# Three attention slots per half chunk in a decoder trunk's input projection, with the convolution and the chunked MLP three chunks sooner

## The chip, the cores and the metric

The kernel runs on one core of a Trainium2 chip. Five engines work side by side and meet through semaphores: TensorE (PE) multiplies matrices, VectorE (DVE), ScalarE (ACT) and GpSimd (POOL) work elementwise, SyncE (SP) issues most transfers. The metric is the device time of one execution in microseconds. The kernel before takes 2140.6 us (median of three runs, 2139.12 to 2141.13).

## The reference

One layer of a hybrid decoder trunk, for 1024 prompt tokens and 64 sample tokens (8 sequences of 8) that share the weights:

```
xn = rmsnorm(x)
h, cg, bg, q, k, v, r, a, u, vv, ga, gb, gc = split(xn @ w_in)      # 1024 -> 8720 columns
y_a = (bg * conv3(cg * h)) @ proj_a                                # short gated convolution
y_b = (rmsnorm(gla(q, k, v, decay(a))) * silu(r)) @ proj_b         # gated linear attention, 4 heads
y_c = (gelu(u) * mix128(rmsnorm(gelu(vv)))) @ proj_c               # MLP over chunks of 128 tokens
x  += (sigmoid(ga)*y_a + sigmoid(gb)*y_b + sigmoid(gc)*y_c) @ w_out
x  += hier_moe(rmsnorm(x))                                         # 64 experts, two per token
return rmsnorm(x), the new convolution, attention and MLP states
```

Everything is float32. The convolution's new states are returned too: `new_conv_sample` holds two rows of 512 channels for each of the 8 sample sequences.

## The kernel before

The kernel is a chain of phases with barriers between them. The change lies in the first: the input projection, with the attention, the convolution and the MLP's mixing laid between its products. Later phases multiply by `proj_a`, `proj_b` and `proj_c`, by `w_out`, route, and run the experts.

**Chunks, halves, groups.** `w_in` is taken in 34 chunks `w` of 256 columns. Chunks 0 to 9 put tokens on the partitions. Chunks 10 to 33 put columns there: each has two halves `f` of 128 columns, and each half three groups `g` of tokens (384, 384 and 320). A group is 24 products (`f_group`, L1754 to L1756: eight slices of 128 inputs, each as three products of high and low parts). Chunks 12 to 15 are q and k of the four heads, 16 (`W_CONV`) to 21 the convolution's inputs, 22 (`W_GATE`) to 33 the gates.

**The weights' way.** SyncE loads a chunk into one of two buffers `RAW` (`load_w`, L547). ScalarE makes the high part `WH` (`split_w`, L1039), VectorE the low part `WL` (`low_w`, L1307). ScalarE splits chunk `w + 1` at the start of chunk `w`, ahead of that chunk's evacuations (`f_evacuate`, L1074), and the products of a chunk alternate between two PSUM banks. So TensorE can run two groups past an evacuation that is late, and then stands.

**The order of work** is written out in each engine's program; every engine walks over the same chunks, halves and groups and takes what belongs to it.

- *Slots.* The attention's 36 steps (4 heads, 8 tiles of 128 tokens and one of 64) run as a pipeline over 42 slots. In slot `s` TensorE transposes the output of step `s - 3` (`og`, L1821) and the key of step `s`, makes the scores and state updates of step `s - 1` and the output of step `s - 2` (L1851 to L1853). ScalarE copies and takes the root mean square; VectorE masks, updates the state and normalises (L1393, writes `og`). `slot_of(w, f, g)` says which slot follows which group: before, the groups 0 and 1 of each half from chunk 16 on. Slots also hold sample-state updates (L1866, L1399).
- *SyncE, per chunk* `w`: load the weights of chunk `w + 2`; issue the loads of its slots (`load_step`, L575 and L576, for the step two slots ahead, once the output four steps before that one is normalised); then `conv_store`, `conv_load`, `mlp_store`, `mlp_load` where they belong to this chunk. SyncE waits in order, so a wait in one of these holds up the next chunk's weights.
- *The convolution* of 128 channels at a time, four pieces `c`: VectorE computes it in the second half of chunk `W_MLP + 2 + c` (L1421 to L1433). `conv_store` (L618 to L621) writes the result to `zT` and the new states; the sample's states go as two stores of 1024 single floats each (`out_dram<-cps`, L621). `conv_load(c + 1)` (L611 to L614) first waits until all stores of piece `c` have landed, as they share buffers. There is none after the fourth piece.
- *The MLP* likewise: TensorE's mixing (`mix`, L1891) and VectorE's product (L1443 to L1449) in the first half of chunk `W_MLP + 3 + c`, `mlp_store` (L631) and `mlp_load` (L627) on SyncE in the same chunk. It is prepared in chunks `W_MLP` and `W_MLP + 1`, once the attention's stores have landed, since it takes their memory.

`W_MLP` is `W_CONV + NSLOTS // 4`, which is 26. The convolution's pieces fall into chunks 28 to 31, the MLP's into 29 to 32. The last weight load (chunk 33) stands in SyncE's chunk 31, ahead of the fourth `conv_store`.

Of the kernel before, what the change touches and what calls it, by code (L numbers as in the profile page):

```python
# [8 lines left out]
ACT = mybir.ActivationFunctionType  # L9
# [45 lines left out]
def trunk(nc, x_prompt, x_sample, state_conv, state_gla, norm1_g, w_in, conv_w, gla_a2, gla_a_b,  # L55
# [20 lines left out]
    with ctx:  # L76
# [370 lines left out]
        W_QK, W_CONV, W_GATE = 12, 16, 22  # L447
# [2 lines left out]
        NW = NTC + len(F_COL)  # L450
        NSTEP = HEADS * NT
        NSLOTS = NSTEP + 6
        W_MLP = W_CONV + NSLOTS // 4

        def is_qk(w):
            return W_QK <= w < W_CONV
# [39 lines left out]

        def slot_of(w, f, g):

            s = ((w - W_CONV) * 2 + f) * 2 + g
            return s if w >= W_CONV and g < 2 and s < NSLOTS else None  # L500

        def step_rows(i):
            return rows_of(i % NT)
# [23 lines left out]
        def _(sp):  # L527
# [9 lines left out]
            def load_w(w):  # L537
                s = w % 2
                if w >= 2:
                    sp.wait_ge(wl_ready, w - 1)  # L540
                if is_qk(w):
                    h = w - W_QK
                    for i, c in enumerate((C_Q, C_K)):
                        sp.dma_start(RAW[s][:, :, i * P:(i + 1) * P], w_in_v[:, :, c + h * P:c + (h + 1) * P]).then_inc(w_in_s[s], 16)
                else:
                    col = (T_COL + F_COL)[w]
                    sp.dma_start(RAW[s][:, :, 0:width(w)], w_in_v[:, :, col:col + width(w)]).then_inc(w_in_s[s], 16)  # L547
# [12 lines left out]
            def store_qk(h):  # L560
                w = W_QK + h
                sp.wait_ge(ev_d, ev_d_count(w, 0, 2))
                sp.dma_start(gq[h, 0], QK[:, 0, :]).then_inc(q_st, 16)
                sp.wait_ge(ev_d, ev_d_count(w, 1, 2))
                sp.dma_start(gq[h, 1:3].rearrange("a p n -> p a n"), QK[:, 1:3, :]).then_inc(k_st, 16)

            def load_step(i):
                h, j, r = i // NT, i % NT, i % 4
                rows = step_rows(i)
                if i >= 4:  # L570
                    sp.wait_ge(g_n, i - 3)
                if j == 0:
                    sp.wait_ge(q_st, 16 * (h + 1))
                    sp.wait_ge(k_st, 16 * (h + 1))
                sp.dma_start(QKT[r][:, :, 0:rows], gq[h].rearrange("a p n -> p a n")[:, :, j * P:j * P + rows]).then_inc(g_in[r], 16)  # L575
                sp.dma_start(VR[r][0:rows], tokd[:, 0:2048].rearrange("n (a c) -> n a c", a=2)[j * P:j * P + rows, :, h * DV:(h + 1) * DV]).then_inc(g_in[r], 16)  # L576

            def load_sample(h):
                if h:
                    sp.wait_ge(g_ss, 16 * h)  # L580
                sp.dma_start(Sd[:], state_gla[0][:, h].rearrange("s d e -> d s e")).then_inc(g_di, 16)
                sp.dma_start(VS[:], tokd[SEQ:NTOK, h * DV:(h + 1) * DV]).then_inc(g_di, 16)
# [9 lines left out]
            def slot(s):  # L592
                if s >= 2 and is_step(s + 2):
                    load_step(s + 2)
                h, j = s // NT - 1, s % NT
                if h >= 0 and j == 0:
                    store_state(h)
                if h >= 0 and j == 5:
                    store_sample_state(h)
                if 0 <= h < HEADS - 1 and j == 6:  # L600
                    load_sample(h + 1)
# [22 lines left out]
            def mlp_load(c):  # L624
                if c:
                    sp.wait_ge(cm_z, c)
                sp.dma_start(uT, feat[c * P + C_U:(c + 1) * P + C_U, :]).then_inc(cm_u, 16)  # L627

            def mlp_store(c):
                sp.wait_ge(cm_z, c + 1)  # L630
                sp.dma_start(zT[(12 + c) * P:(13 + c) * P, :], zc[:]).then_inc(cm_st, 16)  # L631

            def mlp_prepare():
                sp.wait_ge(cm_wd0, 2)
                sp.dma_start(vvt[:, 0:NFULL, :], tokd[0:SEQ, 2048:2560].rearrange("(t p) c -> p t c", p=P)).then_inc(cm_in, 16)
                sp.dma_start(vvt[0:NDEC, NFULL, :], tokd[SEQ:NTOK, 2048:2560]).then_inc(cm_in, 16)
                sp.dma_start(cmg[:], cm_norm_g[0:1].rearrange("a g c -> a (g c)").to_broadcast([P, CONV_CH])).then_inc(cm_in, 16)
                sp.dma_start(cmb[:].rearrange("p g t -> p (g t)"),
                             cm_b[0:1].rearrange("a g t -> a (g t)").to_broadcast([P, NCH * P])).then_inc(cm_in, 16)
                sp.dma_start(wsn[:], cm_ws[0].rearrange("g t s -> t g s")).then_inc(cm_w, 16)  # L640
                for q in range(DEC_B):
                    sp.dma_start(wsd[q * DEC_T:(q + 1) * DEC_T, :, q * DEC_T:(q + 1) * DEC_T],
                                 cm_ws[0][:, 0:DEC_T, 0:DEC_T].rearrange("g t s -> t g s")).then_inc(cm_w, 16)

            for w in range(W_QK, NW):
                if w + 2 < NW:
                    load_w(w + 2)
                if w == W_CONV - 1:
                    for p in range(2):
                        sp.wait_ge(t_st[p], 32 * (NTC // 2))  # L650
                    for i in range(4):
                        load_step(i)
                if is_qk(w):
                    store_qk(w - W_QK)
                if w == W_CONV:
                    sp.wait_ge(g_c, 1)
                    load_sample(0)
                for f in range(2):
                    for g in range(2):
                        if slot_of(w, f, g) is not None:  # L660
                            slot(slot_of(w, f, g))
                if w == W_MLP:
                    mlp_prepare()
                if w == W_MLP + 1:
                    conv_load(0)
                    mlp_load(0)
                c = w - W_MLP - 2
                if 0 <= c < NCH:
                    conv_store(c)
                    if c + 1 < NCH:  # L670
                        conv_load(c + 1)
                c = w - W_MLP - 3
                if 0 <= c < NCH:
                    mlp_store(c)
                    if c + 1 < NCH:
                        mlp_load(c + 1)
# [123 lines left out]
        def _(pool):  # L800
# [88 lines left out]
            for w, f in f_blocks():  # L889
                if w < W_CONV:  # L890
                    continue
                for g in range(2):
                    s = slot_of(w, f, g)
                    if s is not None and is_step(s - 3):
                        store_out(s - 3)
                if (w, f) == (W_MLP, 1):
                    pool.wait_ge(g_ss, 16 * HEADS)
                    pool.wait_ge(g_sv, 16 * HEADS)
                    for r in range(3):
                        pool.wait_ge(g_st[r], 16 * (NSTEP // 3))  # L900
                    pool.memset(wsd[:], 0.0).then_inc(cm_wd0, 1)
                    pool.memset(vvt[:, NFULL, :], 0.0).then_inc(cm_wd0, 1)
                if (w, f) == (W_MLP + 1, 0):
                    pool.wait_ge(cm_w, 16 * (1 + DEC_B))
                    pool.affine_select(out=wsn[:], in_=wsn[:], compare_op=ALU.is_ge, fill=0.0, base=0,
                                       pattern=[[0, NCH], [-1, P]], channel_multiplier=1).then_inc(cm_wd0, 1)
                    pool.affine_select(out=wsd[:], in_=wsd[:], compare_op=ALU.is_ge, fill=0.0, base=0,
                                       pattern=[[0, NCH], [-1, P]], channel_multiplier=1).then_inc(cm_wd0, 1)
                if (w, f) == (W_MLP + 2, 0):
                    pool.wait_ge(cm_v, 1)  # L910
                    pool.dma_start(chunk_v[0].rearrange("b t c -> (b t) c"), vvt[0:NDEC, NFULL, :]).then_inc(v_st, 16)
                if f == 1:
                    store_f(w)
# [105 lines left out]
        def _(act):  # L1019
# [48 lines left out]
            def f_evacuate(w, f, g):  # L1068
                s, (t0, tn) = w % 2, TG[g]
                act.wait_ge(grp_mm, group(w, f, g) + 1)  # L1070
                if (f, g) == (0, 0) and w >= NTC + 2:
                    act.wait_ge(f_st[s], f_st_count(w - 2))
                func = ACT.Gelu_apprx_tanh if w < W_QK else ACT.Sigmoid if w >= W_MLP else ACT.Copy
                act.activation(OF[s][:, f, t0:t0 + tn], ps[:, bank_of(w, f, g), 0:tn], func).then_inc(ev_a, 1)  # L1074

            def decay_start(h):
# [57 lines left out]
            for w, f in f_blocks():  # L1134
# [21 lines left out]
                for g in range(3):  # L1156
                    if not is_qk(w):
                        f_evacuate(w, f, g)
                    s = slot_of(w, f, g)
# [926 lines left out]
```

## Time and profile before

| | |
|---|---|
| median of the timed runs | 2140.6 us |
| time of the profiled execution | 2129.84 us |
| its span | 2128.2 us |
| TensorE, busy | 1792.4 us, 84% |
| VectorE, ScalarE, GpSimd, busy | 27%, 21%, 11% |
| mean granted TensorE clock | 0.926 |
| first phase ends | 1053 us |

The span goes from the first instruction to the last. The profiled execution is one single run; its time is compared with other profiled executions, and the median with other medians. Times in the rows count from the span's start. Waiting, branching and issuing of transfers don't count as busy.

### The profile page before, as it was taken

The page shows a single profiled execution, that of the slowest core. Times are in us where ns is not written, and L with a number is a line of the kernel's source. Part 1 is how long each engine was busy: PE and PEld are TensorE (multiplying, and loading weights), DVE is VectorE, ACT ScalarE, POOL GpSimd, SP SyncE. Part 2 cuts the span into 40 slices and gives each one's busy share as a digit, 9 for nine tenths or more (in the row PEclk, how much of TensorE's full clock was granted, in tenths as well). Part 3 has the DMA queues.
Part 4 walks back from the last instruction along what each step waited for, and adds up shares of the span by engine and source line. Part 5 has one row for each costly group of instructions (what it writes and reads, how often), then busy time and mean ns, then how long its engine had stood idle before and what let it go on. Part 6 is the DMA issues. An engine that isn't in the chain of part 4 may idle for free.

```text
span 2128.2 us, 28771 instructions
## 1 busy us (share of the span) xinstructions
PE 1792.4 (84%) x11447; PEld 1519.9 (71%) x11447; DVE 584.7 (27%) x835; ACT 443.6 (21%) x776; POOL 235.7 (11%) x340
## 2 busy tenths in 40 slices
PE   6999999999999999976579997960788888888850
PEld 6999999998888889976579995850455455555530
DVE  4101113422332324322053333334111111111125
ACT  5222217322222223210131103210111111111112
POOL 0003300000001000000000000013211111111113
PEclk9999999999999999987889997985899999999975
DMA  4752232353444436546564336433699999999967
GB/s 157 210 138 83 88 98 82 112 164 114 136 154 147 155 103 201 118 125 106 137 227 133 123 112 216 158 141 156 246 399 403 407 405 407 406 410 399 407 245 245
DMA packets 202791, 440.19 MB, mean 207 GB/s; under 512 B 40384, under 2 KB 134464, under 8 KB 178128
## 3 DMA queue, kind: packets, MB, share of 16 engines
q1 hardware_dynamic: 168256, 344.27, 45.8%
q0 software_dynamic: 24208, 77.89, 11.5%
q10 hardware_dynamic: 10240, 16.79, 2.2%
q8 instruction: 65, 1.06, 0.3%
q14 instruction: 22, 0.18, 0.0%
HBM read 349.55 MB, written 97.20 MB: 210 GB/s over the span
## 4 chain that ended last, share of the span: by engine, by line
PE 65%; DMA 21%; DVE 5%; issue 3%; SPq 2%; ACT 2%; POOL 1%; DVEq 1%; POOLq 0%; ACTq 0%; PEldq 0%
PE ps L1754 13%; PE ps L1756 13%; DMA E<-in_exp_w_dram 13%; PE ps L1755 13%; PE ps L1792 8%; PE ps L2012 6%; DMA out_dram<-cps 3%; PE ps L2034 3%; PE ps L2002 2%; PE ps L1841 1%; PE ps L1851 1%; DMA FY<-yb,cix 1%; PE ps L1852 1%; PE ps L1866 1%; DMA sg<-zT 1%
## 5 line engine op out<-in xcount | busy, mean ns | idle before, releaser
L1754 PE MATMUL ps<-XH,WH 128*128 128x384 f32 (+1 forms) x1152 | 383.3, 333 | 1.6 <-ACT OF L1074 1.6
L1755 PE MATMUL ps<-XL,WH 128*128 128x384 f32 (+1 forms) x1152 | 377.3, 328 | 0.0
L1756 PE MATMUL ps<-XH,WL 128*128 128x384 f32 (+1 forms) x1152 | 377.3, 328 | 0.0
L2012 PE MATMUL ps<-E,XT 128*64 128x256 f32 x1024 | 266.8, 420 | 75.2 <-issue 58.9
L2013 PE MATMUL ps<-E,XT 128*64 128x256 f32 x1024 | 268.0, 421 | 0.0
L2012 PEld LDWEIGHTS ps<-E,XT 128*64 128x64 f32 x1024 | 149.7, 151 | 144.3 <-issue 90.6
L1754 PEld LDWEIGHTS ps<-XH,WH 128*128 128x128 f32 x1152 | 216.6, 188 | 18.8 <-issue 16.6
L1755 PEld LDWEIGHTS ps<-XL,WH 128*128 128x128 f32 x1152 | 216.8, 188 | 0.0
L1756 PEld LDWEIGHTS ps<-XH,WL 128*128 128x128 f32 x1152 | 216.6, 188 | 0.0
L1754 PE MATMUL ps<-WH,XH 128*128 128x256 f32 (+1 forms) x720 | 203.3, 282 | 1.8 <-DVE WL L1307 1.8
L1755 PE MATMUL ps<-WL,XH 128*128 128x256 f32 (+1 forms) x720 | 203.2, 282 | 0.0
L1756 PE MATMUL ps<-WH,XL 128*128 128x256 f32 (+1 forms) x720 | 203.2, 282 | 0.0
L1307 DVE TENSOR_TENSOR WL<-RAW,WH 128x2048 fp32r<-128x2048 f32 (+1 forms) x34 | 88.8, 2612 | 322.6 <-ACT WH L1039 322.6
L2013 PEld LDWEIGHTS ps<-E,XT 128*64 128x64 f32 x1024 | 149.8, 151 | 0.0
L1074 ACT ACTIVATE OF<-ps 128x384 f32<-128x384 f32 (+1 forms) x120 | 56.8, 473 | 375.8 <-PE ps L1756 375.6
L1754 PEld LDWEIGHTS ps<-WH,XH 128*128 128x128 f32 x720 | 132.1, 183 | 2.1 <-DVE WL L1307 2.1
L1756 PEld LDWEIGHTS ps<-WH,XL 128*128 128x128 f32 x720 | 132.2, 184 | 0.0
L1755 PEld LDWEIGHTS ps<-WL,XH 128*128 128x128 f32 x720 | 131.5, 183 | 0.0
L2034 PE MATMUL ps<-E,HT 128*64 128x512 f32 x512 | 123.9, 605 | 0.4 <-DVE HT L1697 0.4
L1691 DVE TENSOR_TENSOR hid<-ps,sil 64x256 f32<-64x256 f32 x64 | 26.7, 417 | 351.8 <-ACT sil L1244 351.8
L1792 PE MATMUL ps<-ZH,PH 128*128 128x384 f32 (+1 forms) x384 | 86.5, 334 | 32.7 <-DVE ZL L1480 29.6
L2002 PEld LDWEIGHTS ps<-ident,XG 64*128 64x128 f32 x512 | 61.4, 200 | 73.6 <-issue 73.6
(291 smaller groups left out, 2261.5 us busy)
## 6 DMA issues: line engine op xcount, KB each, us to landing
E<-in_exp_w_dram SPq DMA_DIRECT2D x192, 1024.0 KB
RAW<-in_w_in_dram SPq DMA_DIRECT2D x29, 1024.0 KB, 8.1
feat<-OF POOLq DMA_DIRECT2D x20, 1088.0 KB, 7.6
yb<-YS ACTq DMA_DIRECT2D x128, 128.0 KB
sg<-feat SPq DMA_DIRECT2D x24, 544.0 KB, 5.8
tokd<-OT POOLq DMA_DIRECT2D x10, 1024.0 KB, 6.2
cbuf<-feat SPq DMA_DIRECT2D x16, 544.0 KB, 5.4
yb<-yt POOLq DMA_DIRECT2D x3, 2816.0 KB, 19.4
```

The lines of the kernel that those rows point to most:

```text
L1074: act.activation(OF[s][:, f, t0:t0 + tn], ps[:, bank_of(w, f, g), 0:tn], func).then_inc(ev_a, 1)
L1307: dve.tensor_tensor(WL[s][:, :, 0:wd], RAW[s][:, :, 0:wd], WH[s][:, :, 0:wd].bitcast(F32), ALU.subtract).then_inc(wl_ready, 1)
L1691: dve.tensor_tensor(hid[:], ps[0:BR, 2 + st.b, 0:DE], sil[:], ALU.mult).then_inc(h_ready, 1)
L1754: pe.matmul(out, hi, mhi, start=start, stop=False)
L1755: pe.matmul(out, hi, mlo, start=False, stop=False)
L1756: return pe.matmul(out, lo, mhi, start=False, stop=stop)
L1792: last = pe.matmul(ps[:, 3 * f + g, 0:tn], w[:, k, :], x[:, k, t0:t0 + tn], start=(k == 0 and i == 0), stop=(k == nk - 1 and i == 2))
L1841: pe.matmul(ps[:, 4 + b, 0:DV], ket[i % 3][lo:lo + CHUNK, :], VR[r][lo:lo + CHUNK, 0, :], start=True, stop=True).then_inc(g_u, 1)
L2002: last = pe.transpose(xgp[:, k, :], xg[:, k, :], ident[0:BR, 0:BR])
L2012: pe.matmul(ps[0:BR, 2 + b, 0:DE], XT[b][:, k, :], E1[s][:, 1, k, :], start=(k == 0), stop=(k == KD - 1))
L2013: last = pe.matmul(ps[BR:P, 2 + b, 0:DE], XT[b][:, k, :], E1[s][:, 0, k, :], start=(k == 0), stop=(k == KD - 1))
L2034: last = pe.matmul(ps[i * BR:(i + 1) * BR, 5 + b, :], HT[:, k, :], E2[s][:, k, i * 512:(i + 1) * 512], start=(k == 0), stop=(k == 1))
```

## The change

`slot_of` gives a slot to each of the three groups of a half, so chunks 16 to 22 hold all 42 slots, six each. `W_MLP` becomes `W_CONV + NSLOTS // 6`, which is 23: the MLP's preparation, the convolution and the MLP stand three chunks sooner in every engine's program. The convolution's pieces fall into chunks 25 to 28, the MLP's into 26 to 29. SyncE and GpSimd walk over three groups per half. The evacuation's function, which hung on `W_MLP`, is written so that it stays as it was: sigmoid from chunk 26 on.

```diff
-        W_MLP = W_CONV + NSLOTS // 4
+        W_MLP = W_CONV + NSLOTS // 6
...
         def slot_of(w, f, g):
-            s = ((w - W_CONV) * 2 + f) * 2 + g
-            return s if w >= W_CONV and g < 2 and s < NSLOTS else None
+            s = ((w - W_CONV) * 2 + f) * 3 + g
+            return s if w >= W_CONV and s < NSLOTS else None
...
                 for f in range(2):                                  # SyncE
-                    for g in range(2):
+                    for g in range(3):
                         if slot_of(w, f, g) is not None:
                             slot(slot_of(w, f, g))
...
-                for g in range(2):                                  # GpSimd
+                for g in range(3):
                     s = slot_of(w, f, g)
...
-                func = ACT.Gelu_apprx_tanh if w < W_QK else ACT.Sigmoid if w >= W_MLP else ACT.Copy
+                func = ACT.Gelu_apprx_tanh if w < W_QK else ACT.Sigmoid if w >= W_GATE + 4 else ACT.Copy
```

## Rows read from the trace of the kernel before

**Rows 1.** The page, part 1: TensorE's busy time, share of the span, instructions

```profile
PE 1792.4 (84%) x11447; PEld 1519.9 (71%) x11447; DVE 584.7 (27%) x835; ACT 443.6 (21%) x776; POOL 235.7 (11%) x340
```

**Rows 2.** Windows: stretch, its length, busy time (instructions) per engine, clock, DMA share, GB/s

```profile
445.41:825.56 380.15, 379.42 (x2198) 323.85 (x2197) 105.37 (x223) 94.99 (x257) 35.04 (x53) 1.00 0.44 140
```

**Rows 3.** Timeline, ScalarE's evacuations, chunks 16 and 17: start, us, operation [idle before]

```profile
472.18 0.44 ACT L1074 ACTIVATE OF<-ps 128x320 f32<-128x320 f32 x1 [2.86 <-PE ps L1756]
...
476.39 0.49 ACT L1074 ACTIVATE OF<-ps 128x384 f32<-128x384 f32 x1 [1.97 <-PE ps L1756]
...
483.20 0.49 ACT L1074 ACTIVATE OF<-ps 128x384 f32<-128x384 f32 x1 [3.56 <-PE ps L1756]
...
489.30 0.44 ACT L1074 ACTIVATE OF<-ps 128x320 f32<-128x320 f32 x1 [2.85 <-PE ps L1756]
```

**Rows 4.** The chain of waits, 850 to 1000 us: start, us, what

```profile
863.54 26.16 DMA out_dram<-cps
...
906.72 21.63 DMA out_dram<-cps
...
938.71 4.68 DMA cbuf<-feat
...
953.27 25.91 DMA out_dram<-cps
...
987.03 4.36 DMA cbuf<-feat
```

**Rows 5.** Timeline, TensorE after its two standstills

```profile
944.76 3.38 PE L1891 MATMUL ps<-wsT,vvt 128*128 128x128 f32 x16 [14.02 <-DVE zc L1449]
...
992.76 3.78 PE L1891 MATMUL ps<-wsT,vvt 128*128 128x128 f32 x16 [20.79 <-DVE zc L1449]
```

**Rows 6.** Timeline, a slot's last product and VectorE's normalised output

```profile
478.37 0.38 PE L1853 MATMUL ps<-SR,QKT 128*64 128x256 f32 x1
...
479.91 0.48 DVE L1393 SCALAR_TENSOR_TENSOR og<-ps,orc,VR 128x256 f32<-128x256 f32 x1
```

**Rows 7.** DMA issues, 654 to 672 us: KB each, us from issue to landing

```profile
RAW<-in_w_in_dram SPq DMA_DIRECT2D x1, 1024.0 KB, 13.3
...
VR<-tokd SPq DMA_DIRECT2D x1, 256.0 KB, 5.0
```

**Rows 8.** Timeline, SyncE's issues at a chunk's edge and near the phase's end

```profile
653.71 0.36 SPq L575 DMA_DIRECT2D QKT<-gq  x1
...
655.15 0.58 SPq L547 DMA_DIRECT2D RAW<-in_w_in_dram  x1
...
987.51 0.86 SPq L547 DMA_DIRECT2D RAW<-in_w_in_dram  x1
...
1000.32 1.67 SPq L621 DMA_DIRECT2D out_dram<-cps  x2
...
1002.66 0.43 SPq L627 DMA_DIRECT2D cbuf<-feat  x1
```

**Rows 9.** DMA issues, 999 to 1030 us

```profile
cbuf<-feat SPq DMA_DIRECT2D x1, 544.0 KB, 24.9
```

**Rows 10.** Timeline, ScalarE: the weights' split, which waits for their load, and the evacuation

```profile
946.32 1.91 ACT L1039 ACTIVATE WH<-RAW 128x2048 fp32r<-128x2048 f32 x1 [19.31 <-DMA RAW<-in_w_in_dram]
948.14 0.47 ACT L1074 ACTIVATE OF<-ps 128x384 f32<-128x384 f32 x1
...
995.09 1.91 ACT L1039 ACTIVATE WH<-RAW 128x2048 fp32r<-128x2048 f32 x1 [26.85 <-DMA RAW<-in_w_in_dram]
```

**Rows 11.** Timeline, TensorE: the third group of chunk 33 begins

```profile
1027.33 0.31 PE L1754 MATMUL ps<-XH,WH 128*128 128x320 f32 x1
```

**Rows 12.** Windows of 2 us; the granted clock stands third from the end

```profile
934.00:936.00 2.00, 0.00 (x0) 0.00 (x0) 0.00 (x0) 0.00 (x0) 0.00 (x0) 0.50 1.02 416
...
946.00:948.00 2.00, 2.00 (x13) 2.00 (x13) 1.87 (x3) 1.68 (x1) 0.00 (x0) 0.60 0.00 0
...
998.00:1000.00 2.00, 2.00 (x11) 2.00 (x10) 1.93 (x3) 0.00 (x0) 0.00 (x0) 0.80 0.00 0
```

## The prediction

> **What bounds the kernel now.** I read the page first. TensorE is busy for 84% of the span [rows 1], so the question is where it idles and whether the change reaches that place. The change lies in the phase of the input projection, between 445 and 1053 us, which falls into two stretches that behave differently.
>
> The first holds the attention slots, from the first evacuation of chunk 16 to the last of chunk 26. TensorE works for 379.42 of its 380.15 us at full clock [rows 2]. ScalarE's evacuations give the price of the pieces: two of them stand one product group apart, plus a slot if one lies between. From 472.18 to 476.39 (a group of 384 columns, no slot) it is 4.21 us; from 476.39 to 483.20 (the same group and a slot) 6.81, so a slot costs TensorE 2.60; from 483.20 to 489.30 (a group of 320 columns and a slot) 6.10, so that group costs about 3.50 [rows 3]. The slot at 476.2 has two groups between it and the slot ahead of it, the slot at 483.0 one; both cost the same. The longer pause buys nothing there.
>
> In the second stretch, from chunk 28 on, the chain of waits sets the pace. The convolution of each 128 channels ends in two stores of single floats (`out_dram<-cps`), which take 26.16, 21.63 and 25.91 us in the chain [rows 4]. SyncE waits for them before it loads the next channels, and the weights of a later chunk stand behind that wait in its program. TensorE stands still twice, for 14.02 and 20.79 us, each time until the chunked MLP's VectorE result is there [rows 5].
>
> **The change, part by part.** *The slots.* All 42 stay, with the same instructions; chunks 16 to 22 carry six each where chunks 16 to 26 carried four (and two). TensorE's work in them is moved, not removed: 0 us. What can change is a wait. A new pause of one 320-column group, 3.50 us, now lies between the slot after group 1 and the one after group 2. What has to fit in it: the slot's last product starts at 478.37 and takes 0.38, and VectorE's normalised output, which the next slot transposes first, is complete at 479.91 + 0.48 = 480.39, thus 1.64 us after the slot [rows 6]. 1.86 us are left. At the chunk's edge ScalarE's high part of the weights and VectorE's low part come behind the slot's own work in program order, so they do not delay it.
>
> *The slots' loads.* A load of a step is issued when the normalised output of the step four ahead of it is written, and needed two slots later. That lead was three groups and a slot (4.21 + 3.50 + 4.21 + 2.60 = 14.5) less 1.64; now the least is two groups and a slot, 4.21 + 2.60 + 3.50 = 10.3, less 1.64: 8.7 us. In the fullest stretch before, with a state store, a weight load and a feature store together, a step load took 5.0 us and the weight load 13.3 [rows 7]. SyncE issues such a weight load 1.4 us behind a chunk's last step load [rows 8], and the next step load is issued 4.21 + 2.60 = 6.8 us behind that one; it is wanted at 6.8 + 8.7 = 15.5 on this scale, when the weights ahead of it have landed at 14.7. Its own bytes could make it up to 2 us late. I take 0 for the six edges of chunks together, the 5.0 being the nearest row; the ends are 0 and 12 (six times 2). Nothing here can gain, since TensorE has no idle time to give back.
>
> *The convolution and MLP, three chunks sooner.* Their steps keep their places relative to each other and to the groups around them, so the preparation, the four store chains and both standstills come along. They start some 70 us sooner, three chunks of 2 x (4.21 + 4.21 + 3.50) = 24 us less two slots, and three chunks of products follow them instead of leading them: 0 us. (The times below are those of the trace before, at the place that answers to them.) The state store that the MLP's preparation waits for gets two more groups to hide in; no idle stood there before [rows 2], so that gives nothing. Sigmoid still starts at chunk 26, and fewer table loads on ScalarE free an engine that is busy for a quarter of that stretch [rows 2].
>
> *What comes behind them.* Here the programs differ. Before, the last weights (chunk 33) are issued at 987.51, ahead of the last convolution store at 1000.32. After that store SyncE issues an MLP store and, at 1002.66, one MLP load [rows 8]. That load of 544 KB, behind the single floats in the same queue, takes 24.9 us [rows 9] and lands at 1027.6. It costs nothing, because only the last MLP piece needs it and no weights come after it.
>
> Now the same store stands in chunk 28 and three chunks of weights (31, 32, 33) are still to load. The first is issued right behind that MLP load, at the place of 1002.66 + 0.43 = 1003.1. The two earlier pairs show what a weight load adds to an MLP load issued just before it: MLP loads land at 938.71 + 4.68 = 943.39 and 987.03 + 4.36 = 991.39 [rows 4], and the splitting of the weights, which waits for their load, starts at 946.32 and 995.09 [rows 10], 2.9 and 3.7 us later. So chunk 31's weights land at 1027.6 + 3.3 = 1030.9 (1030.5 to 1031.3). ScalarE must split them before it evacuates chunk 30's first group: that evacuation starts 1.82 us after the split and takes 0.47 [rows 10], so TensorE gets its bank at 1033.2. Before, the third group of the chunk at this place began at 1027.33 [rows 11]. The new standstill moves it by 5.9 us (5.4 to 6.3).
>
> The next two loads are not caught: SyncE issues them only after VectorE's last MLP result, which waits for the MLP store behind the same floats, and then they have about a whole chunk, 24 us.
>
> The Trainium skill (DMA: Bandwidth & Descriptors, section on the anatomy of one DMA) puts a transfer at about 2.0 us plus its bytes at 436 GB/s, an estimate of 4.4 us for this megabyte; by it the weights would land at 1007.5 and this term would be 0. The 24.9 us of [rows 9], for half the bytes, speak against it at this place.
>
> *The clock.* TensorE's granted clock was 0.50 of full (1.2 GHz) some 3.3 us after the engine stopped at 930.7. It was back at 2.4 GHz about 2.4 us after the restart at 944.76 in one case and 6.0 us after the one at 992.76 in the other [rows 5, 12]. The new standstill lasts 6 us or more, so I expect the fall, and half of 2.4 to 6.0 us lost: 1.2 to 3.0, I take 2.1.
>
> **Sum.** 0 + 0 + 5.9 + 2.1 = +8.0 us (6.6 to 9.3) on the profiled execution's 2129.84, so 2137.8. The timed runs have a median of 2140.6, 10.8 above the profiled one; a difference carries over: 2148.6.
>
> **The rivals.**
>
> *The weights are not held up* (no change). For it: a weight load without such stores ahead of it took 13.3 us even in the fullest stretch [rows 7]; at 1003.1 that means 1016.4. In time is 1027.33 - 1.82 - 0.47 = 1025.0, so the term would be 0: 2140.6. Against it: the MLP load issued 0.5 us earlier in the same queue. The rule of the Trainium skill above would give this outcome. A landing by 1027 leaves at most 2 us, which is also within the bound below.
>
> *The single-float stores get shorter* (faster). The same bytes took 21.63 in one case and 26.16 and 25.91 in two others [rows 4]. If in the new surroundings all four took 21.6, the chain would shorten by 4.5 and 4.3, and the last by some 4.3, and TensorE's standstills with it: 8.0 - 13.1 = -5.1, 2135.5. It decides from 12.3 us saved in all on. Against it: their neighbours in the queues stay the same until the last one.
>
> *The dense slots wait* (slower still). Late step loads at the edges of chunks, up to 12 us on top: 2149 to 2161. For it: 8.7 us of lead beside a weight load of 13.3; against it: 1.86 us of slack in the chain and the step load of 5.0 beside it.
>
> *The slots don't get denser*, for instance because a wait lets ScalarE or SyncE through only as often as before: then the first stretch keeps its length and only the order differs. In the program nothing holds a slot to the old places, so I give it no chance of its own.
>
> **How the numbers follow.** Forecast 0.64, no hold-up 0.18, shorter stores 0.10, dense slots 0.08. The forecast's own range is 2146 to 2151, wider if the stores vary by 2 us. The range of 2139 to 2154 takes in nearly all of the forecast, the outcome of no change and half of the dense slots. A measurement of this kernel can tell about 0.2% (4.3 us) from no change. Faster by more: most of the shorter stores, 0.09. Within: no hold-up, the rest of the shorter stores and the forecast's lower tail, 0.25. Slower: 0.66.
>
> **What would show it.** Right: TensorE without idle time from chunk 16 to 22, with evacuations about 4.2 + 2.6 and 3.5 + 2.6 us apart in every half chunk; the standstills of about 14 and 21 us at chunks 28 and 29; then a third of 6 to 8 us in chunk 30, ended by an evacuation behind the weights' split, which waited for the load of chunk 31; that load with some 28 us from issue to landing; and a granted clock of 0.50 at its end. Wrong: a weight load of 7 to 13 us there, waits of TensorE for `QKT` or `og` in the slots, or single-float stores of under 22 us throughout.

## The result, and the profile after

The changed kernel takes 2152.16 us (median of five runs, 2147.72 to 2159.27), the kernel before beside it 2139.9 (2139.01 to 2141.13): a ratio of 1.0061, 95% interval 1.004 to 1.0083. It is slower, by 12.3 us where 8.0 were forecast, and just above the 2146 to 2151 that the forecast by itself allowed. A repetition with twelve runs (below) gave 2147.26 against 2137.42, +9.8 us, ratio 1.0039 (1.0016 to 1.0063).

The profiled execution of after took 2152.16 us, which is its median. That of before took 2129.84, near the lower end of all its runs (2127.97 to 2154.26 in the repetition). So the two traces differ by 22.3 us, some 10 more than the medians, and a difference between them is not all the change's.

*The slots' stretch.* Windows of after, the stretches from the first evacuation of chunk 16 to the last of chunk 23 and from there to the last of chunk 33 (columns as in [rows 2]), and the page's busy shares:

```profile
448.19:756.14 307.95, 307.53 (x1765) 252.44 (x1764) 98.31 (x219) 79.74 (x236) 32.78 (x50) 1.00 0.49 156
756.14:1065.12 308.98, 257.30 (x1518) 254.81 (x1516) 72.33 (x62) 50.98 (x76) 8.96 (x13) 0.91 0.47 104
```
```profile
PE 1802.3 (84%) x11447; PEld 1528.0 (71%) x11447; DVE 584.6 (27%) x835; ACT 440.6 (20%) x774; POOL 234.2 (11%) x340
```

TensorE works for 307.53 of 307.95 us in the first: the dense slots cost it no wait that counts (0.42 us idle, against 0.73 in [rows 2]). Three chunks without slots take 3 x 23.79 us (chunks 31 to 33 of after); with them the stretch is 379.3 us long, against 380.15 [rows 2]. The page alone would not show the loss: the instruction count and the share of 84% are those of [rows 1].

ScalarE's evacuations in chunk 16 of after, as in [rows 3]:

```profile
476.75 0.44 ACT L1074 ACTIVATE OF<-ps 128x320 f32<-128x320 f32 x1 [2.86 <-PE ps L1756]
483.52 0.49 ACT L1074 ACTIVATE OF<-ps 128x384 f32<-128x384 f32 x1 [1.73 <-PE ps L1756]
490.33 0.49 ACT L1074 ACTIVATE OF<-ps 128x384 f32<-128x384 f32 x1 [3.56 <-PE ps L1756]
496.43 0.44 ACT L1074 ACTIVATE OF<-ps 128x320 f32<-128x320 f32 x1 [2.86 <-PE ps L1756]
```

From each to the next it is 6.77, 6.81 and 6.10 us: 4.21 + 2.60 twice and 3.50 + 2.60, a slot behind every group at the old price.

*The second stretch.* Here the time went. The three chunks without slots taken off, 308.98 leaves 237.6 us, against 217.37 before (826.00 to 1043.37, TensorE busy 180.44): +20.2. Idle time of TensorE: 308.98 - 257.30 = 51.7 against 36.9, +14.8. The other 5.5 are the same products at a lower clock (257.30 - 71.4 = 185.9 against 180.4). The stretch of before, and TensorE's wait of 1.6 us in it that is spoken of below:

```profile
826.00:1043.37 217.37, 180.44 (x1086) 178.71 (x1084) 65.20 (x59) 38.56 (x55) 7.75 (x10) 0.91 0.56 124
```
```profile
1023.05 0.45 PE L1754 MATMUL ps<-XH,WH 128*128 128x384 f32 x1 [1.65 <-ACT OF L1074]
```

The chain of waits of after (start, us, what):

```profile
793.68 25.53 DMA out_dram<-cps
...
837.38 24.50 DMA out_dram<-cps
...
887.13 29.14 DMA out_dram<-cps
...
940.70 32.42 DMA RAW<-in_w_in_dram
```

The first three rows answer to those of [rows 4]. The last is new: in before no weight load stands behind the fourth stores. TensorE's waits of over 2 us in the timeline of after:

```profile
878.63 3.78 PE L1891 MATMUL ps<-wsT,vvt 128*128 128x128 f32 x16 [17.14 <-DVE zc L1449]
...
930.37 3.78 PE L1891 MATMUL ps<-wsT,vvt 128*128 128x128 f32 x16 [23.11 <-DVE zc L1449]
...
961.82 0.44 PE L1754 MATMUL ps<-XH,WH 128*128 128x384 f32 x1 [3.04 <-ACT OF L1074]
...
975.49 0.64 PE L1754 MATMUL ps<-XH,WH 128*128 128x320 f32 x1 [7.66 <-ACT OF L1074]
```

The two standstills of [rows 5] came along (40.3 us together against 34.8), and a third stands in chunk 30, in two pieces of 10.7 us, at a place where before has a wait of 1.6. What holds it is on SyncE (timeline, issues):

```profile
937.93 1.63 SPq L621 DMA_DIRECT2D out_dram<-cps  x2
...
940.23 0.43 SPq L627 DMA_DIRECT2D cbuf<-feat  x1
940.70 0.88 SPq L547 DMA_DIRECT2D RAW<-in_w_in_dram  x1
```

and on ScalarE, whose evacuation of the chunk's first group frees the bank that the third group needs (it answers to [rows 10]):

```profile
973.15 1.91 ACT L1039 ACTIVATE WH<-RAW 128x2048 fp32r<-128x2048 f32 x1 [11.38 <-DMA RAW<-in_w_in_dram]
974.96 0.85 ACT L1074 ACTIVATE OF<-ps 128x384 f32<-128x384 f32 x2
```

Chunk 31's weights are issued behind the fourth single-float stores and land 32.42 us later; ScalarE splits them and only then evacuates two groups at once. The view of DMA traffic from 937 to 975 us, in 40 slices (busy share in tenths, GB/s), shows why:

```profile
DMA  0986959990301959299924692997889999999999
GB/s 32 394 163 6 14 5 14 18 14 0 5 0 5 18 9 32 5 32 23 18 14 18 60 69 23 142 96 96 162 209 359 376 405 415 403 398 332 344 379 385
...
cbuf<-feat SPq DMA_DIRECT2D x1, 544.0 KB, 27.6
```

From the fourth slice to the 25th (940 to 961 us) the DMA engines are busy for much of the time and move at most 69 GB/s: single floats. From there on, transfers at 96 GB/s and more come only in the last 15 slices. The Trainium skill (DMA: Bandwidth & Descriptors, section on queues, rings and completion order) says that each DMA engine takes a queue's descriptors in order; this trace agrees. The Trainium skill's price for a single transfer (the same page, section on the anatomy of one DMA), given there for transfers that GpSimd issues, makes an estimate of 4.4 us for this megabyte. It does not hold here behind such stores: 32.42 was measured. Whether the load would land sooner from another engine's queue is not tested; in one chunk sooner (below) a store of 1088 KB that GpSimd issued beside such stores took 17.5 us, and the same store later in that trace 4.5.

### The profile page after: what moved, and what is told of

Read it like the earlier page. It is cut to its first block, busy times and chain, and to the rows that moved or that the text cites. A ratio compares the mean times of both kernels' runs of the same rounds, so it can differ in the third digit from the quotient of the medians.

```text
span 2150.5 us, 28769 instructions
## 1 busy us (share of the span) xinstructions
PE 1802.3 (84%) x11447; PEld 1528.0 (71%) x11447; DVE 584.6 (27%) x835; ACT 440.6 (20%) x774; POOL 234.2 (11%) x340
## 2 busy tenths in 40 slices
DMA packets 202791, 440.19 MB, mean 205 GB/s; under 512 B 40384, under 2 KB 134464, under 8 KB 178128
## 4 chain that ended last, share of the span: by engine, by line
PE 61%; DMA 26%; DVE 5%; issue 2%; SPq 2%; ACT 2%; POOL 1%; DVEq 1%; POOLq 0%; ACTq 0%; PEldq 0%
DMA E<-in_exp_w_dram 15%; PE ps L1754 13%; PE ps L1756 12%; PE ps L1755 12%; PE ps L1792 8%; PE ps L2012 5%; DMA out_dram<-cps 4%; PE ps L2034 2%; DMA RAW<-in_w_in_dram 2%; PE ps L2002 1%; DMA FY<-yb,cix 1%; PE ps L1841 1%; PE ps L1851 1%; PE ps L1852 1%; PE ps L1866 1%
## 5 line engine op out<-in xcount | busy, mean ns | idle before, releaser
L1754 PE MATMUL ps<-XH,WH 128*128 128x384 f32 (+1 forms) x1152 | 385.3, 334 | 10.7 <-ACT OF L1074 10.7
L2012 PE MATMUL ps<-E,XT 128*64 128x256 f32 x1024 | 268.9, 423 | 73.1 <-issue 54.0
```

The lines of the kernel that those rows point to most:

```text
L1754: pe.matmul(out, hi, mhi, start=start, stop=False)
L2012: pe.matmul(ps[0:BR, 2 + b, 0:DE], XT[b][:, k, :], E1[s][:, 1, k, :], start=(k == 0), stop=(k == KD - 1))
```

## Experiments

The main theory: the loss is one weight load that stands behind the fourth single-float stores; dense slots and the earlier place of everything else cost nothing. The rivals: the dense slots cost something; the convolution and MLP cost more at their new place; the loss grows with the number of weight loads behind the stores; the stores themselves got slower.

**Before again** (no edit).

> The kernel before, unchanged, for a second trace. Late weights (theory): two standstills of TensorE in chunks 31 and 32 of about 14 and 21 us, none in chunk 33 for a weight load; single-float stores of 21 to 27 us. Longer chain (rival: the first two standstills grew by some 8 us in the changed kernel since the stores' surroundings changed): the same as in the first trace to 2 us. If they vary by 5 us or more here, that part of the change's loss is the stores' own spread.

Measured: 2131.0 us in this one run, like the profiled one near the lower end. The single-float stores took 27.42, 21.80 and 25.30 us in the chain, TensorE's two standstills 33.1 together. The times of [rows 4] and [rows 5] repeat to some 2 us. Evacuations that start late for no reason in the chain, of which more below, occur in before too.

**After again** (no edit, twelve runs).

> The changed kernel, unchanged. Both: 0.4 to 0.8% slower. Late weights: a third standstill of 6 to 12 us in chunk 30, with some 28 to 33 us from the issue of chunk 31's weights to their landing; what the chunks 25 to 29 take more than chunks 28 to 32 before varies. Longer chain: chunks 25 to 29 again 8 us longer than before.

Measured: 2147.26 us (2143.23 to 2154.45), ratio 1.0039 (1.0016 to 1.0063). The chain, and TensorE's third standstill in the timeline:

```profile
793.92 27.18 DMA out_dram<-cps
...
838.53 29.15 DMA out_dram<-cps
...
890.22 26.64 DMA out_dram<-cps
...
941.72 32.21 DMA RAW<-in_w_in_dram
```
```profile
976.30 0.63 PE L1754 MATMUL ps<-XH,WH 128*128 128x320 f32 x1 [12.15 <-ACT OF L1074]
```

With a wait of 0.49 us ahead of it the standstill is 12.6 us long, a little above what was expected. The late landing repeats to 0.2 us (32.21 against 32.42); the stores do not (29.15 against 24.50 for the second piece). The two older standstills are 39.1 us together, and chunks 25 to 29 take 178.4 us where chunks 28 to 32 took 172.2 and 172.1 in the two traces of before (first trace of after: 180.8). So the rival of the longer chain is still open here: 6 to 9 us in both pairs of traces.

**Only the slots**: dense as in after, the convolution and MLP at their old chunks.

```diff
-        W_MLP = W_CONV + NSLOTS // 6
+        W_MLP = W_CONV + NSLOTS // 4
```

> Only the slots are denser; convolution and MLP stay at chunk 26 (W_MLP = W_CONV + NSLOTS // 4). Late weights: no loss, ratio 1.000 within 0.2%, as the last weights are issued ahead of the fourth store again. Slots (rival): slower by what the slots wait for, 3 us or more, with idle time of TensorE in chunks 16 to 22. Longer chain from the new order of the slots: the standstills in chunks 31 and 32 longer by 5 us or more.

Measured: 2138.08 us (2130.05 to 2143.78), ratio 1.0001 (0.998 to 1.0022). The dense slots neither cost nor bring anything that can be measured. The loss comes from the place of the convolution and MLP. In this kernel's trace the two standstills are 36.2 us together, yet chunks 28 to 32 take 179.4 us, as long as chunks 25 to 29 of after, with the convolution and MLP at their old place. A stretch that is 7 us longer thus comes without the move as well.

**Early load**: after, with chunk 31's weights issued ahead of the fourth `conv_store`.

```diff
-                if w + 2 < NW:
+                if w + 2 < NW and w != W_MLP + NCH + 2:
                     load_w(w + 2)
...
+                    if c == NCH - 1:
+                        load_w(w + 3)
                     conv_store(c)
```

> The changed kernel, with the load of chunk 31's weights issued ahead of the fourth convolution store instead of behind it. Late weights: the third standstill goes, 8 to 12 us back, ratio to the kernel before 1.000 to 1.003. Longer chain: most of the loss stays, ratio 1.004 or more. Landing of chunk 31's weights: 7 to 9 us after issue by the first theory.

Measured: 2138.72 us (2133.48 to 2144.55), ratio 1.0008 (0.999 to 1.0026): 8.5 us less than after again, measured beside it, and nine of its twelve runs are below the fastest of after's. SyncE's timeline and ScalarE's (in this kernel lines are two higher):

```profile
914.87 1.88 SPq L547 DMA_DIRECT2D RAW<-in_w_in_dram  x2
...
929.81 1.67 SPq L621 DMA_DIRECT2D out_dram<-cps  x2
```
```profile
955.63 0.44 ACT L1076 ACTIVATE OF<-ps 128x320 f32<-128x320 f32 x1 [8.29 <-remote]
955.96 1.90 ACT L1041 ACTIVATE WH<-RAW 128x2048 fp32r<-128x2048 f32 x1
```

Both chunks' weights (30 and 31) are on their way 15 us ahead of the stores, and the split waits for no transfer. Chunk 31's land 10.7 us after their issue, later than the 7 to 9 expected, directly behind another megabyte, and in time all the same. One load, moved from behind the fourth stores and the MLP's store and load to ahead of them, takes back 8.5 us of the 9.8. Everything else of the change stays in, so neither the earlier place nor the denser slots cost anything that can be told from before: the interval leaves room for some 2 us less to 6 us more. The loads of chunks 32 and 33 are issued behind the fourth stores here as well, at 965.63, once these have landed; they land within 7.1 us. The single-float stores of this execution, in the chain:

```profile
793.81 24.76 DMA out_dram<-cps
...
837.04 24.69 DMA out_dram<-cps
...
884.12 23.65 DMA out_dram<-cps
```

Up to the moved load this kernel and after issue the same instructions, yet three executions of these give 73.1, 79.2 (after) and 83.0 us (after again) for the three stores. That is their own spread, not the change.

**One chunk sooner**: dense slots, with the convolution and MLP one chunk sooner than before instead of three, so that one weight load (chunk 33) stands behind the fourth stores, not three.

```diff
-        W_MLP = W_CONV + NSLOTS // 6
+        W_MLP = W_CONV + NSLOTS // 4 - 1
```

> Dense slots, and convolution and MLP only one chunk sooner (W_MLP = W_CONV + NSLOTS // 4 - 1), so that one weight load, chunk 33's, comes behind the fourth convolution store instead of three. Late weights: one load is enough, the loss is that of the whole change, ratio 1.003 to 1.006, with a third standstill of TensorE in chunk 32. A loss that grows with each chunk put behind the convolution (rival): a third of it, ratio 1.001 to 1.002.

Measured: 2147.95 us (2144.36 to 2159.97) against 2136.74, ratio 1.0055 (1.0032 to 1.0077). The chain:

```profile
943.14 21.75 DMA out_dram<-cps
...
989.25 33.51 DMA RAW<-in_w_in_dram
```

TensorE's third standstill, in chunk 32 this time, is 13.8 us long:

```profile
1025.12 0.63 PE L1754 MATMUL ps<-XH,WH 128*128 128x320 f32 x1 [13.81 <-ACT OF L1074]
```

The full loss comes with one load, and does not grow with three. It takes a load that is issued while the fourth stores are under way; the early load's last two, issued after those had landed, cost nothing.

**No single floats**: after, without the two stores of single floats per piece (the sample's convolution states are not written).

```diff
-                for b in range(2):
-                    sp.dma_start(conv_s[0][:, b, c * P:(c + 1) * P].rearrange("s p -> p s"),
-                                 cps[:, :, DEC_T + b]).then_inc(cv_st, 16)
```

> The changed kernel without the two stores of single floats per piece: the sample's new convolution state is not written. Late weights: all three standstills go, since SyncE waits only for the long rows and the prompt's 256 floats: chunks 25 to 30 in about 150 us instead of 213 to 224, ratio to the kernel before 0.975 to 0.985. If the stores only happen to lie where TensorE would wait anyway (rival): ratio above 0.995. ScalarE's pauses of 3 to 7 us between TensorE's last product and the evacuation, seen only beside these stores, go too if the stores cause them.

Measured: 2089.53 us (2088.5 to 2092.43), ratio to before 0.9782 (0.9751 to 0.9813). Windows, second stretch:

```profile
756.00:1004.00 248.00, 247.16 (x1520) 246.40 (x1518) 72.41 (x62) 51.41 (x76) 9.03 (x14) 1.00 0.46 130
```

Chunks 25 to 30 take 151.1 us. All three standstills and the falls of the clock in this stretch are gone with these stores. They were the cause of the first two as well, not only of the third.

**Transposed states**, on after and on before: VectorE copies the 16 sample columns and the two prompt columns of each piece into a small buffer; TensorE transposes it in the last chunk, ScalarE copies the 18 rows of 512 channels out of PSUM, and SyncE stores them as rows. Nothing is left out.

```diff
-                sp.dma_start(conv_p[0, 0][:, c * P:(c + 1) * P].rearrange("k p -> p k"), cpp[:, SEQ:SEQ + 2]).then_inc(cv_st, 16)
-                for b in range(2):
-                    sp.dma_start(conv_s[0][:, b, c * P:(c + 1) * P].rearrange("s p -> p s"),
-                                 cps[:, :, DEC_T + b]).then_inc(cv_st, 16)
...
+                if w == NW - 1:
+                    sp.wait_ge(cm_wc, 4)
+                    sp.dma_start(conv_s[0].rearrange("s k c -> (s k) c"), cso[0:2 * DEC_B, :]).then_inc(cv_st, 16)
+                    sp.dma_start(conv_p[0, 0], cso[2 * DEC_B:2 * DEC_B + 2, :]).then_inc(cv_st, 16)
...
+                        act.activation(cso[:], ps[0:2 * DEC_B + 2, 2, :], ACT.Copy).then_inc(cm_wc, 1)
...
+                dve.tensor_copy(cst[:, c, 0:2 * DEC_B].rearrange("p (s b) -> p s b", b=2), cps[:, :, DEC_T:DEC_T + 2])
+                dve.tensor_copy(cst[:, c, 2 * DEC_B:], cpp[:, SEQ:SEQ + 2])
...
+                        for c in range(NCH):
+                            last = pe.transpose(ps[0:2 * DEC_B + 2, 2, c * P:(c + 1) * P], cst[:, c, :], ident[:])
```

> The changed kernel, all results written, but the convolution's new states are collected on chip, transposed by TensorE in the last chunk and stored as rows of 512 floats: no single-float stores at all. Late weights: no standstill, chunks 25 to 30 in about 150 us, ratio to the kernel before 0.975 to 0.982. Rival (the loads and the row stores of each piece alone are longer than a chunk): standstills of 5 us or more stay, ratio 0.985 to 0.995.

> The same on the kernel before. Late weights: the two old standstills go, some 44 us, ratio 0.977 to 0.982, and no difference to the changed kernel with the same edit (within 0.2%), since the change itself then moves only work that TensorE does anyway. Rival (the change has a loss or gain of its own beside the late weights): the two differ by more than 0.2%.

Measured: 2088.55 us on after (2086.42 to 2090.79; ratio 0.977, 0.9744 to 0.9797) and 2091.81 on before (2088.56 to 2092.91; 0.9784, 0.9757 to 0.9812). Both beat both kernels. SyncE's timeline and the windows of the second stretch, on after:

```profile
996.22 0.36 SPq L677 DMA_DIRECT2D out_dram<-cso  x1
996.63 0.29 SPq L678 DMA_DIRECT2D out_dram<-cso  x1
```
```profile
756.00:1004.00 248.00, 246.89 (x1519) 246.01 (x1518) 73.10 (x70) 51.06 (x76) 9.19 (x14) 1.00 0.38 130
```

and on before, where the stretch begins at 826:

```profile
826.00:1004.00 178.00, 178.00 (x1104) 177.21 (x1102) 65.96 (x67) 38.93 (x56) 7.57 (x10) 1.00 0.47 155
```

TensorE works through in both, as it does without the stores. With them gone the change itself makes 3.3 us (0.16%), which is below what can be told apart; the last evacuations of the phase end at 1003.36 and 1004.56. The Trainium skill (DMA: Bandwidth & Descriptors, section with rules for kernel authors) says that a last dimension with a stride becomes one descriptor per element and should be made contiguous; the runs agree: with the eight stores of 1024 floats gone the profile counts 194471 DMA packets instead of 202791, 8320 fewer, and rows in place of single floats save 45 us of 2137 on before.

## Why the prediction was right, step by step

*The slots, 0*: right. The first stretch shows it, and the kernel with the slots alone is at 1.0001 (0.998 to 1.0022). Of the rival of dense slots, with up to 12 us, nothing shows.

*The convolution and MLP moved, 0*: right to what can be measured. The early load keeps the move and is at 1.0008. The two older standstills are 40.3 and 39.1 us in the two traces of after, but 33.8 in the early load's and 36.1 in that of one chunk sooner; with the old place they are 34.8, 33.1 and 36.2. The ranges overlap. It is the spread of the single-float stores, which the argument had named only as a rival and as a width of the range.

*The weights held up, 5.9*: the mechanism is shown, by the trace, by the early load that undoes it and by the one load that suffices. The size was too small. The landing came 32.4 us after the issue, not 27.8: the MLP load ahead took 27.6, not 24.9 [rows 9], and the weights followed it by some 5 us, not 3.3. How long after the issue of the fourth stores TensorE begins its third group, in all seven traces with such stores:

| weight load | trace | us behind the fourth stores' issue |
|---|---|---|
| ahead | before, before again | 27.0, 27.2 |
| ahead | only the slots, early load | 30.0, 32.2 |
| behind | after, after again | 37.6, 37.4 |
| behind | one chunk sooner | 38.7 |

The prediction had 27.0 from [rows 8, 11] and 27.0 + 5.9 = 32.9 for the change. The load adds 8.8 us from mean to mean (29.1 to 37.9), 5.2 to 11.7 from single trace to single trace. The place with the load ahead varies because TensorE stands there too at times, 6.1 us in the early load's trace, behind evacuations that start late (last section); how far, one trace of before could not show. The next two loads were not caught, as the prediction said: in after they are issued from 969.65 on and land within 7.5 us.

*The clock, 2.1*: right in kind and size, though one of its two sources was misread: 0.60 in the window from 946 to 948 [rows 12] puts the rise at 947.6, 2.8 us after the restart at 944.76 and not 2.4. Windows of 2 us of after around the end of the third standstill (the granted clock stands third from the end):

```profile
971.00:973.00 2.00, 0.00 (x0) 0.00 (x0) 0.00 (x0) 0.00 (x0) 0.00 (x0) 0.50 1.00 339
...
977.00:979.00 2.00, 2.00 (x9) 2.00 (x9) 0.38 (x1) 0.00 (x0) 0.00 (x0) 0.50 0.20 20
...
981.00:983.00 2.00, 2.00 (x14) 2.00 (x13) 0.00 (x0) 0.44 (x1) 0.00 (x0) 1.00 0.51 179
```

and TensorE's timeline behind it:

```profile
975.92 0.47 PE L1755 MATMUL ps<-XL,WH 128*128 128x320 f32 x1
...
980.19 0.32 PE L1756 MATMUL ps<-XH,WL 128*128 128x320 f32 x1
980.35 0.32 PE L1754 MATMUL ps<-XH,WH 128*128 128x320 f32 x1
980.50 0.31 PE L1755 MATMUL ps<-XL,WH 128*128 128x320 f32 x1
```

At 0.50 (1.2 GHz) 17 products begin from 975.92 to 980.19, thus 16 distances of 0.267 us; later it is 0.15. 16 x 0.117 = 1.9 us lost. The shorter stop ahead of 961.82 brought the clock down as well, to 0.53 from 963 to 965 us, which was not foreseen; it is not the load's doing, since the early load's trace has such a stop too (4.19 us, then 0.50 from 957 to 959).

*The sum, +8.0*: 8.5 between after again and the early load, which differ in that one load alone; 9.8 and 12.3 between the medians of after and before in two comparisons. All lie above the forecast, as the traces' terms do: 8.8 + 1.9 = 10.7. Two executions of one program can differ by more than the whole effect: before's runs lie up to 26 us apart.

*The rivals.* Weights not held up: wrong, since 13.3 us [rows 7] was the price without such stores ahead, 32.4 the price with them. Shorter single-float stores: they took 24.5 to 29.1 in after, so not shorter; that three executions of the same instructions spread by 10 us means that such a rival can't be read off one trace.

## What to carry to other kernels

When a step is moved in an engine's program, look at what comes behind it in the same queue: a slow store that nobody waited for becomes a standstill once a load on the path is issued right behind it. Then ask whether the slow store is needed in that form: moving the load won back 8.5 us; giving the store rows instead of single floats won 45 us in the old order (2136.74 to 2091.81) and some 59 in the new (2147.26 to 2088.55, medians of two comparisons). And compare one trace with one trace only after seeing how far two traces of the same kernel lie apart.

## What the runs showed of the hardware that was not expected

Two stores of 1024 single floats, 4 KB each, take 21.6 to 34.1 us over all traces, and the same instructions' three sum to 73.1, 79.2 and 83.0 us in three executions.

While they run, some of ScalarE's evacuations start late, although the group's products are done and ScalarE is idle. In the early load's execution, TensorE's last product of such a group and its first products of the next two groups:

```profile
945.23 0.31 PE L1758 MATMUL ps<-XH,WL 128*128 128x320 f32 x1
947.49 0.41 PE L1756 MATMUL ps<-XH,WH 128*128 128x384 f32 x1 [1.95 <-ACT OF L1076]
956.12 0.44 PE L1756 MATMUL ps<-XH,WH 128*128 128x384 f32 x1 [4.19 <-ACT OF L1076]
```

The group is done at 945.54 by the profile; its evacuation starts at 955.63, in the early load's row with 8.29 us of idle time. The trace's events of the semaphore that counts TensorE's groups (`grp_mm`) show that ScalarE was not the one that paused: TensorE's increment for this group comes at 955.61, 10.1 us after the product; for the groups before the stores it is 0.02 us behind. The increments of ScalarE and VectorE around it are 0.01 us behind their instructions. (The ends of products are modelled, but TensorE had begun and ended another group in between.) The profile finds no instruction that close to a signal this late, so it writes `remote` in some cases and puts the whole wait down to TensorE in others, as in before, where an evacuation at 1022.56 stands 5.4 us behind its group.

Counted as the time from the product's end, or the end of ScalarE's own work if that is later, delays of over 0.6 us sum to 2.7 to 17.5 us in the seven traces with these stores, 7.0 and 12.0 of them in the two of before. In the three kernels without the stores there is none. That they hang on the stores is shown thereby; why TensorE's signal is late beside them is open, and no run here tries it.
